# GpSimd sums the ranks of the match matrices by halves in a product-key expert retrieval

## The chip, the cores and the metric

One Trainium2 core runs the whole program as one launch. The metric is the time of one execution on the device in microseconds. The kernel before was run three times: median 3213.93 us, lowest 3206.36, highest 3214.76.

## The reference

The kernel computes one decoder layer for 1024 tokens of width 1024: gated linear attention and differential attention side by side, an output projection, and then a mixer that retrieves experts by product keys (PEER). Only the retrieval matters here. For each of 8 heads a token has two query halves; each is scored against 128 keys, the best 16 of both are kept, and of the sums of these two lists the best 16 pairs are kept again. What leaves this part is, for each token, head and pick, the two key numbers and a softmax weight:

```
s = einsum('thpd,hpkd->thpk', q, sub_keys)
s_top, i_top = top_k(s, 16)                  # two lists, p = 0, 1
cand_s = s_top[:, :, 0, :, None] + s_top[:, :, 1, None, :]
cand_i = i_top[:, :, 0, :, None] * 128 + i_top[:, :, 1, None, :]
best_s, best_pos = top_k(cand_s, 16)
idx = take_along_axis(cand_i, best_pos)      # which experts
g = softmax(best_s)
```

After that every token takes rows `idx` of the tables `u` and `v` (16384 x 1024 each), and its output is the sum of gelu(x . u) g v.

## The kernel before

The program is a row of stages, one after the other: `project_in`, `gla_states`, `gla_outputs`, `diff_attention`, `project_out`, `retrieve`, `spread_weights`, `experts`. Each has one instruction stream per engine, written out by hand, with counting semaphores between the engines; each engine works through its own stream in order. Each stage ends for all engines together.

The change lies in `retrieve` (L1353). It walks over the 8 heads, h = 2 hh + b; heads 0, 1 and 6, 7 are written out, heads 2 to 5 are a loop. All 1024 tokens are handled at once: 128 partitions x 8 tiles (NT) of tokens.

- TensorE, in `step` (L1475) for head h: transpose an expert tile (h-1,1), `queries(h+1)` and `scores(h+1)`, then the hidden products of two expert tiles of 128 experts for the tokens of six tiles (`E.hidden`, both halves of tile (h-1,1) and of tile (h,0)) with a transpose between. These tiles are work of a later stage, done early. The last step (head 7) has no queries or scores and does the tile (7,1) as well. Every product is three matmuls (L238 to L240) of float16 parts: high x high, low x high, high x low. So the low parts, `u_lo` for a tile and `w_lo` for the weights of a head, must be there first.
- ScalarE (L1549) copies and splits: the high part of each tile (L1309) and its full copy (L1311), the split of the next weights (L1528, L1530), queries and scores out of PSUM, gelu of the tiles (L1336), and the exponential of head h (L1576), which stands behind the gelu of tile (h-1,1).
- GpSimd (L1612) for head h: `u_lo` of tile (h-1,1) (`E.low`, L1317), `w_lo` of head h+2 (`low_w`, L1610; not in heads 6 and 7), `u_lo` of tile (h,0), then for both lists n = 0, 1 the multiply of the match matrix (L1628), then the weights (L1631). All in this order.
- VectorE (L1693) for head h: the best 16 of both lists (`top16`: MAX8, FIND_INDEX8, MATCH_REPLACE8), the 62 candidate sums (L1705; kept in 64 columns a tile of tokens), the best 16 of these, `shifted` (L1716, which releases the exponential), arithmetic that turns a position among the candidates into the ranks of the two keys (L1721 to L1746), the softmax sum (L1748, waits for the exponential), and `find` (L1742).

How a rank becomes a key number: `find` compares the rank of each pick with 0 to 15 and leaves a match matrix `match[:, n]` of 16 x 128 float16 values a partition, with a 1 where the rank agrees. GpSimd multiplies it by the 16 key numbers of the list (`top_f`), so one of the 16 planes holds the key number and the others 0. The sum over the 16 planes is the key number. VectorE makes this sum with `index_sum` (L1684), a reduction over a strided view, for the head before, in the middle of its own head (L1728); after the last head it makes the two sums of head 7 at once (L1761).

The planes are free again for the next `find` when `index_done` says so (L1741). At the end TensorE waits for all sums and all weights (L1511, L1512), transposes the three picked lists of six tiles of tokens (L1519), ScalarE copies them out (L1601), and the stage ends. VectorE puts together the row numbers of the other two tiles (L1764).

`Chain` (L68) is a helper: `link` issues an instruction, counts it on a semaphore and lets the same engine wait for it.

Of the kernel before, what the change touches and what calls it, by code (L numbers as in the profile page):

```python
# [27 lines left out]
ALU = mybir.AluOpType  # L28
ACT = mybir.ActivationFunctionType
AX = mybir.AxisListType  # L30

P = 128
# [3 lines left out]
NT = SEQ // P  # L36
# [10 lines left out]
PEER_H, NKEYS, QDIM, TOPK = 8, 128, 256, 16  # L47
# [13 lines left out]
BASE = 64  # L61
# [41 lines left out]
def lanes(ap, *shape):  # L103

    axis = shape[0]
    return ap.unsqueeze(axis).broadcast_to(list(shape[1:]))
# [1246 lines left out]
def retrieve(nc, io, T):  # L1353
# [3 lines left out]
    with ExitStack() as ctx:  # L1357
# [13 lines left out]
        top_f = S.sb("top_f", [P, 2, NT, 2, TOPK], F16)  # L1371
# [10 lines left out]
        weight = S.sb("weight", [P, NT, TOPK])  # L1382
        total = S.sb("total", [P, NT])
        carrier = S.sb("carrier", [1, 5])
        match = S.sb("match", [P, 2, TOPK, NT * TOPK], F16)
        picked = [S.sb(f"picked{n}", [P, NT, PICKS]) for n in range(3)]
        bank = [S.ps(f"bank{r}", [P, 4, NKEYS]) for r in range(4)]
# [17 lines left out]
        matched = S.sem("matched")  # L1405
        index_done = S.sem("index_done")
# [197 lines left out]
        @block.gpsimd  # L1604
        def _(pool):
            E.prime_gpsimd(pool)

            def low_w(h, slot):
                pool.wait_ge(w_hi_done, h + 1)
                nc.gpsimd.tensor_tensor(w_lo[slot][:], w_in[:], w_hi[slot][:], ALU.subtract).then_inc(w_lo_done, 1)  # L1610

            def step(hh, b, first=False, last=False):  # L1612
                h = 2 * hh + b
                if not (first and b == 0):
                    E.low(pool, h - 1, 1)
                else:
                    E.low(pool, h, 0)
                if not last:
                    low_w(h + 2, b)
                if not (first and b == 0):  # L1620
                    E.low(pool, h, 0)
                if last and b:
                    E.low(pool, h, 1)
                for n in range(2):

                    pool.wait_ge(found, 2 * h + n + 1)
                    got = match[:, n].rearrange("p a (t k) -> p a t k", t=NT)
                    nc.gpsimd.tensor_tensor(got, got, top_f[:, b, :, n, :].rearrange("p t a -> p a t").unsqueeze(  # L1628
                        3).broadcast_to([P, TOPK, NT, TOPK]), ALU.mult).then_inc(matched, 1)
                pool.wait_ge(total_done, h + 1)  # L1630
                nc.gpsimd.tensor_tensor(picked[2][:, :, bass.ds(h * TOPK, TOPK)], weight[:],  # L1631
                                        lanes(total[:], 2, P, NT, TOPK), ALU.mult).then_inc(weight_done, 1)

            low_w(1, 1)
            for b in range(2):
                step(0, b, first=True)
            with pool.Fori(1, PAIRS - 1) as hh:
                for b in range(2):
                    step(hh, b)
            for b in range(2):  # L1640
                step(PAIRS - 1, b, last=True)

        @block.vector
        def _(dve):
            dve.sem_inc(index_done, BASE)
            dve.wait_ge(w_hi_done, 1)
            nc.vector.scalar_tensor_tensor(w_lo[0][:], w_in[:], S_W, w_hi[0][:], ALU.mult,
                                           ALU.subtract).then_inc(w_lo_done, 1)
# [31 lines left out]
            def hold(c):  # L1680

                c.step(nc.vector.tensor_copy(carrier[:, 4:5], T.iota[0:1, 0:1]))

            def index_sum(h, n):  # L1684

                dve.wait_ge(matched, 2 * h + n + 1)
                out = picked[n][:, :, bass.ds(h * TOPK, TOPK)]
                nc.vector.tensor_reduce(out, match[:, n].rearrange("p a (t k) -> p t k a", t=NT), AX.X,
                                        ALU.add).then_inc(index_done, 1)

            STEPS = 152

            def step(hh, b, first=False):  # L1693
                h = 2 * hh + b
                c = Chain(dve, vec_step, STEPS * h)
                if not (first and b == 0):
                    c.wait()
                dve.wait_ge(s_out, 4 * h + 4)
                hold(c)
                top16(c, [[(s[:, t, m, :], s2[:, t, m, :], top[:, t, m, :], top_i[:, t, m, :]) for t in range(NT)]  # L1700
                          for m in range(2)])
                nc.vector.tensor_copy(top_f[:, b], top_i[:]).then_inc(s_used, 1)
                at = 0
                for a, n, width in PAIRINGS:
                    c.step(nc.vector.tensor_tensor(  # L1705
                        cand[:, :, at:at + n * width].rearrange("p t (a b) -> p t a b", a=n),
                        top[:, :, 0, a:a + n].unsqueeze(3).broadcast_to([P, NT, n, width]),
                        top[:, :, 1, 0:width].unsqueeze(2).broadcast_to([P, NT, n, width]), ALU.add))
                    at += n * width
                c.wait()  # L1710
                hold(c)
                top16(c, [[(cand[:, t, :], cand2[:, t, :], best[:, t, :], pos[:, t * TOPK:(t + 1) * TOPK])
                           for t in range(g * NT // 2, (g + 1) * NT // 2)] for g in range(2)])
                if not (first and b == 0):
                    dve.wait_ge(weight_done, h)
                nc.vector.tensor_tensor(weight[:], best[:], best[:, :, 0:1].broadcast_to([P, NT, TOPK]),  # L1716
                                        ALU.subtract).then_inc(shifted, 1)

                c.step(nc.vector.tensor_scalar(part[:, 0, :], pos[:], 3, None, ALU.logical_shift_right))  # L1721
                c.step(nc.vector.tensor_scalar(part[:, 1, :], pos[:], 2, None, ALU.logical_shift_right))
                c.step(nc.vector.tensor_copy(pos_f[:], pos[:]))
                c.wait()
                c.step(nc.vector.tensor_scalar(row[0][:], part[:, 0, :], -1.0, 0.0, ALU.add, ALU.max))
                if not (first and b == 0):
                    for n in range(2):
                        index_sum(h - 1, n)  # L1728
                c.wait()
                c.link(nc.vector.scalar_tensor_tensor(row[1][:], part[:, 1, :], -6.0, row[0][:], ALU.add, ALU.max))  # L1730
                c.link(nc.vector.scalar_tensor_tensor(row[2][:], pos_f[:], -48.0, row[1][:], ALU.add, ALU.max))
                c.step(nc.vector.tensor_scalar(start[0][:], row[2][:], 8.0, 8.0, ALU.mult, ALU.add))
                c.step(nc.vector.tensor_scalar(start[1][:], row[2][:], 4.0, 24.0, ALU.mult, ALU.add))
                c.step(nc.vector.tensor_copy(part_f[:, 0, :], row[2][:]))
                c.wait()
                c.step(nc.vector.scalar_tensor_tensor(start[2][:], row[2][:], 16.0, start[0][:], ALU.mult, ALU.min))
                c.step(nc.vector.scalar_tensor_tensor(start[3][:], row[2][:], 48.0, start[1][:], ALU.add, ALU.min))
                c.wait()

                def find(n):  # L1740
                    dve.wait_ge(index_done, BASE + 2 * h)  # L1741
                    nc.vector.tensor_tensor(match[:, n], lanes(part_f[:, n, :], 1, P, TOPK, NT * TOPK), ranks[:],  # L1742
                                            ALU.is_equal).then_inc(found, 1)

                c.link(nc.vector.tensor_tensor(start[4][:], start[2][:], start[3][:], ALU.min))
                c.link(nc.vector.tensor_tensor(part_f[:, 1, :], pos_f[:], start[4][:], ALU.subtract))  # L1746
                dve.wait_ge(weighted, h + 1)
                c.link(nc.vector.tensor_reduce(total[:], weight[:], AX.X, ALU.add))  # L1748
                nc.vector.reciprocal(total[:], total[:]).then_inc(total_done, 1)
                for n in range(2):  # L1750
                    find(n)
                assert c.n == STEPS, c.n

            dve.wait_ge(ranks_done, 1)
            for b in range(2):
                step(0, b, first=True)
            with dve.Fori(1, PAIRS) as hh:
                for b in range(2):
                    step(hh, b)
            for n in range(2):  # L1760
                index_sum(PEER_H - 1, n)  # L1761
            dve.wait_ge(index_done, BASE + 2 * PEER_H)
            dve.wait_ge(weight_done, PEER_H)
            nc.vector.scalar_tensor_tensor(T.row_index[:], picked[0][:, 0:NS, :], float(NKEYS), picked[1][:, 0:NS, :],  # L1764
# [571 lines left out]
def hybrid_block(nc, io):  # L2336
    dense = nc.dram_tensor("dense_weights", [NTB, NKEYS, NKEYS * TB], F32, kind="Internal").ap()
    kept = nc.dram_tensor("early_tiles", [N_EARLY * NKEYS, DSEQ], F32, kind="Internal").ap()
    with ExitStack() as whole, ExitStack() as peer, ExitStack() as out:
# [22 lines left out]
        with ExitStack() as picks:  # L2362
            S = Space(nc, picks, "p")
            T.picked_all = S.sb("picked_all", [P, 3 * DSEQ])
            T.picked_t = [T.picked_all[:, n * DSEQ:(n + 1) * DSEQ] for n in range(3)]
            stage(nc, retrieve, io, T)
            peer.close()
            T.first = allocate_first(Space(nc, whole, "x"))
            stage(nc, spread_weights, io, T)
# [26 lines left out]
```

## Time and profile before

| | |
|---|---|
| median of three runs | 3213.93 us |
| the profiled execution | 3208.9 us |
| its span (first to last instruction) | 3207.2 us |
| TensorE busy | 3043.3 us, 95% |
| VectorE busy | 2321.1 us, 72% |
| GpSimd busy | 1279.3 us, 40% |
| ScalarE busy | 1004.6 us, 31% |
| `retrieve` in it | about 704 to 1078 us |

The profile is of one execution. Its times are in microseconds from the start of the span unless marked ns. Engines are PE (TensorE matmuls), PEld (its weight loads), DVE (VectorE), ACT (ScalarE), POOL (GpSimd), SP (SyncE). PEclk is the clock that was granted to TensorE, 1.00 being full speed. Spans on POOL are rough. Tiles of `retrieve` carry the prefix r_; tiles that several stages use carry p_ or x_. The stage's scores lie in `p_picked_all`.

### The profile page before, as it was taken

What the parts mean: (1) busy time and instruction counts of PE and PEld (TensorE: products, weight loads), DVE (VectorE), ACT (ScalarE), POOL (GpSimd) and SP (SyncE); (2) the same over time, 40 slices, a digit from 0 to 9 for tenths busy, and PEclk for the clock granted to TensorE, in tenths of its full rate; (3) what the DMA queues carried; (4) which work ended last, traced back from release to release, by engine and by line L of the source; (5) the groups of instructions that cost most, each with busy time, mean ns of one, the idle gap of its engine ahead of it and who ended that gap; (6) DMA issues with size and microseconds to landing.
All of it is one profiled execution on the core that took longest, in us unless ns stands there. A gap on an engine that the chain in (4) does not pass through costs nothing. (4 is left out here: it accounts for less than half of the span.)

```text
span 3207.2 us, 49336 instructions
## 1 busy us (share of the span) xinstructions
PE 3043.3 (95%) x17450; PEld 1711.2 (53%) x17450; DVE 2321.1 (72%) x4680; ACT 1004.6 (31%) x1471; POOL 1279.3 (40%) x899
## 2 busy tenths in 40 slices
PE   8898889889999699999969999999999999999999
PEld 4444645445555477777635555555555554444444
DVE  3234465438999666666558888888888888999996
ACT  4322255323343355555411222222222222222221
POOL 1021111002443212212156666666655555555662
PEclk9999567899999799999989999999999999999999
DMA  3210010121121244555488888878888888888884
GB/s 106 70 40 0 14 40 1 34 79 55 64 73 52 93 175 186 196 196 185 171 283 287 271 292 280 274 272 289 287 275 274 272 273 287 303 305 292 309 293 174
DMA packets 256174, 594.91 MB, mean 185 GB/s; under 512 B 20768, under 2 KB 127408, under 8 KB 252976
## 3 DMA queue, kind: packets, MB, share of 16 engines
q1 hardware_dynamic: 180016, 318.63, 29.3%
q0 software_dynamic: 73728, 268.47, 23.7%
q10 hardware_dynamic: 2304, 6.29, 0.6%
q8 instruction: 59, 0.97, 0.1%
q14 instruction: 67, 0.55, 0.1%
HBM read 513.63 MB, written 79.69 MB: 185 GB/s over the span
## 5 line engine op out<-in xcount | busy, mean ns | idle before, releaser
L238 PE MATMUL f_y<-f_v_hi,f_a_hi 128*128 128x512 f16 x1536 | 583.5, 380 | 9.5 <-DVE p_h L2212 9.5
L239 PE MATMUL f_y<-f_v_lo,f_a_hi 128*128 128x512 f16 x1536 | 583.3, 380 | 0.0
L240 PE MATMUL f_y<-f_v_hi,f_a_lo 128*128 128x512 f16 x1536 | 583.3, 380 | 0.0
L2179 POOL DMA_INDIRECT f_rows<-in_peer_u,p_row_index x256 | 355.9, 1390 | 207.0 <-DVE f_rows L2220 124.4
L2179 POOL DMA_INDIRECT f_rows<-in_peer_v,p_row_index x256 | 310.9, 1215 | 280.7 <-DVE p_h L2230 252.4
L2220 DVE SCALAR_TENSOR_TENSOR f_rows<-f_rows,p_xs 128x1024 f32<-128x1024 f32 x256 | 379.8, 1517 | 46.5 <-DMA f_rows<-in_peer_u,p_row_index 46.5
L2230 DVE SCALAR_TENSOR_TENSOR p_h<-f_rows,f_row_a,p_h 128x1024 f32<-128x1024 f32 x256 | 394.3, 1540 | 17.6 <-DMA f_rows<-in_peer_v,p_row_index 10.8
L2212 DVE SCALAR_TENSOR_TENSOR p_h<-f_y,p_h 128x512 f32<-128x512 f32 x384 | 262.9, 685 | 109.5 <-PE f_y L240 107.5
L2190 POOL TENSOR_TENSOR f_v_lo<-f_v_in,f_v_hi 128x1024 f16<-128x1024 f32 x128 | 283.6, 2216 | 145.0 <-ACT f_v_hi L2154 143.7
L238 PE MATMUL f_hid<-p_act_hi,x_u_hi 128*128 128x384 f16 x1008 | 330.5, 328 | 2.0 <-DVEq L2197 2.0
L239 PE MATMUL f_hid<-p_act_lo,x_u_hi 128*128 128x384 f16 x1008 | 330.3, 328 | 0.0
L240 PE MATMUL f_hid<-p_act_hi,x_u_lo 128*128 128x384 f16 x1008 | 330.1, 327 | 0.0
L1829 DVE TENSOR_TENSOR e_right<-p_iota,p_picked_all 128x512 f16<-128x512 f32 x192 | 138.3, 720 | 181.6 <-PE e_tab L1851 181.6
L1317 POOL TENSOR_TENSOR e_u_lo<-e_u_all,e_u_hi 128x1024 f16<-128x1024 f32 x48 | 106.5, 2219 | 404.0 <-ACT e_u_all L1311 404.0
L238 PE MATMUL e_hid<-p_act_hi,e_u_hi 128*128 128x384 f16 x768 | 251.4, 327 | 4.5 <-POOL e_u_lo L1317 4.5
L238 PEld LDWEIGHTS f_y<-f_v_hi,f_a_hi 128*128 128x128 f16 x1536 | 150.4, 98 | 194.2 <-DVE p_h L2212 17.8
L239 PE MATMUL e_hid<-p_act_lo,e_u_hi 128*128 128x384 f16 x768 | 251.4, 327 | 0.0
L240 PE MATMUL e_hid<-p_act_hi,e_u_lo 128*128 128x384 f16 x768 | 251.4, 327 | 0.0
L240 PEld LDWEIGHTS f_y<-f_v_hi,f_a_lo 128*128 128x128 f16 x1536 | 150.5, 98 | 181.8 <-issue 1.1
L239 PEld LDWEIGHTS f_y<-f_v_lo,f_a_hi 128*128 128x128 f16 x1536 | 150.5, 98 | 176.5 <-issue 0.8
L2161 ACT ACTIVATE f_a_hi<-x_gel 128x768 f16<-128x768 f32 x128 | 107.7, 841 | 327.1 <-DVE x_gel L2254 327.1
L2154 ACT ACTIVATE f_v_hi<-f_v_in 128x1024 f16<-128x1024 f32 x128 | 134.8, 1053 | 193.4 <-DMA f_v_in<-in_peer_v 177.3
(311 smaller groups left out, 5461.4 us busy)
## 6 DMA issues: line engine op xcount, KB each, us to landing
f_v_in<-in_peer_v SPq DMA_DIRECT2D x128, 512.0 KB, 5.2
dense_weights<-e_stage SPq DMA_DIRECT2D x24, 2048.0 KB, 8.7
f_g_in<-dense_weights SPq DMA_DIRECT2D x32, 1536.0 KB, 15.6
x_u_in<-in_peer_u SPq DMA_DIRECT2D x64, 512.0 KB, 4.9
e_u_in<-in_peer_u SPq DMA_DIRECT2D x48, 512.0 KB, 4.1
x_gel<-early_tiles SPq DMA_DIRECT2D x64, 384.0 KB, 3.4
early_tiles<-e_gel SPq DMA_DIRECT2D x48, 384.0 KB, 2.5
a_w_in<-in_w_in SPq DMA_DIRECT2D x24, 512.0 KB, 3.8
```

Of the source, the lines that this page charges most:

```text
L238: pe.matmul(out, a_hi, b_hi, start=first, stop=False)
L239: pe.matmul(out, a_hi, b_lo, start=False, stop=False)
L240: return pe.matmul(out, a_lo, b_hi, start=False, stop=last)
L1317: self.nc.gpsimd.tensor_tensor(self.u_lo[b][:], self.u_all[:], self.u_hi[b][:], ALU.subtract).then_inc(self.u_lo_done, 1)
L1829: nc.vector.tensor_tensor(right[r][:], lanes(T.iota[:], 1, P, BANK_T, P), lanes(key1_t[:, toks], 2, P, BANK_T, P), ALU.is_equal)
L2154: nc.scalar.activation(v_hi[g][j][:], v_in[m % 2][:], ACT.Copy).then_inc(v_hi_done, 1)
L2161: nc.scalar.activation(a_hi[g][j][:], gel[m % 2][:], ACT.Copy).then_inc(a_hi_done, 1)
L2179: nc.gpsimd.indirect_dma_start(out=rows[q % ROWS][:], out_offset=None, in_=table, in_offset=bass.IndirectOffsetOnAxis(ap=T.row_index[:, ti ...
L2190: nc.gpsimd.tensor_tensor(v_lo[g][j][:], v_in[m % 2][:], v_hi[g][j][:], ALU.subtract).then_inc(v_lo_done, 1)
L2212: nc.vector.scalar_tensor_tensor(T.h[:, NS + t, cols], y[k % 2][:], 1.0 / S_A, T.h[:, NS + t, cols], ALU.mult, ALU.add).then_inc(y_added, 1)
L2220: nc.vector.scalar_tensor_tensor(row, row, 1.0, T.xs[:, tile, :], ALU.mult, ALU.mult, accum_out=row_hid[:, tile, pick:pick + 1]).then_inc( ...
L2230: nc.vector.scalar_tensor_tensor(T.h[:, tile, :], row, row_a[:, tile, pick:pick + 1], T.h[:, tile, :], ALU.mult, ALU.add).then_inc(row_use ...
```

## The change

VectorE's `index_sum` is gone, from the middle of each head and from the end. GpSimd, after each multiply, adds the upper half of the 16 planes to the lower half: 8 planes onto 8, 4 onto 4, 2 onto 2, each in place in float16, and then the last two planes into `picked[n]` in float32. That is 1024, 512, 256 and 128 elements a partition. Between them GpSimd waits for its own result each time, counted on `matched`, which nobody else reads any more. `index_done` is now counted up by GpSimd, and its start value is set there too. The multiply itself, `find`, the waits for `index_done` and all other streams are as they were.

```diff
+        SUMS = 4
         match = S.sb("match", [P, 2, TOPK, NT * TOPK], F16)
@@ gpsimd
+            pool.sem_inc(index_done, BASE)
+
             def step(hh, b, first=False, last=False):
@@
                     pool.wait_ge(found, 2 * h + n + 1)
                     got = match[:, n].rearrange("p a (t k) -> p a t k", t=NT)
-                    nc.gpsimd.tensor_tensor(got, got, top_f[:, b, :, n, :].rearrange("p t a -> p a t").unsqueeze(
-                        3).broadcast_to([P, TOPK, NT, TOPK]), ALU.mult).then_inc(matched, 1)
+                    c = Chain(pool, matched, SUMS * (2 * h + n))
+                    c.link(nc.gpsimd.tensor_tensor(got, got, top_f[:, b, :, n, :].rearrange("p t a -> p a t").unsqueeze(
+                        3).broadcast_to([P, TOPK, NT, TOPK]), ALU.mult))
+                    for rest in (8, 4, 2):
+                        c.link(nc.gpsimd.tensor_tensor(match[:, n, 0:rest], match[:, n, 0:rest],
+                                                       match[:, n, rest:2 * rest], ALU.add))
+                    assert c.n == SUMS
+                    nc.gpsimd.tensor_tensor(picked[n][:, :, bass.ds(h * TOPK, TOPK)],
+                                            *(match[:, n, a, :].rearrange("p (t k) -> p t k", t=NT) for a in range(2)),
+                                            ALU.add).then_inc(index_done, 1)
                 pool.wait_ge(total_done, h + 1)
@@ vector
-            dve.sem_inc(index_done, BASE)
@@
-            def index_sum(h, n):
-
-                dve.wait_ge(matched, 2 * h + n + 1)
-                out = picked[n][:, :, bass.ds(h * TOPK, TOPK)]
-                nc.vector.tensor_reduce(out, match[:, n].rearrange("p a (t k) -> p t k a", t=NT), AX.X,
-                                        ALU.add).then_inc(index_done, 1)
@@
-                if not (first and b == 0):
-                    for n in range(2):
-                        index_sum(h - 1, n)
@@
-            for n in range(2):
-                index_sum(PEER_H - 1, n)
             dve.wait_ge(index_done, BASE + 2 * PEER_H)
```

## Rows read from the trace of the kernel before

**Rows 1.** The page: its head line, and TensorE's line of part 1.

```profile
span 3207.2 us, 49336 instructions
...
PE 3043.3 (95%) x17450; PEld 1711.2 (53%) x17450; DVE 2321.1 (72%) x4680; ACT 1004.6 (31%) x1471; POOL 1279.3 (40%) x899
```

**Rows 2.** Waits of TensorE, 736 to 1060: us in total, times, longest us.

```profile
PE r_hid L238 <- POOL r_u_lo L1317: 7.8, 5, 6.2
PE r_hid L238 <- ACT r_gel L1336: 2.1, 4, 0.5
```

**Rows 3.** Busy time by window: length, then PE, PEld, DVE, ACT, POOL; PEclk.

```profile
854.00:896.00 42.00, 41.47 (x240) 24.01 (x239) 39.42 (x227) 17.09 (x21) 18.25 (x8) 1.00 0.22 70
...
1058.00:1074.00 16.00, 0.19 (x1) 0.19 (x2) 11.62 (x14) 1.59 (x2) 8.89 (x3) 0.56 0.06 25
```

**Rows 4.** Timeline of VectorE: start, duration, operation; first heads, and head 7.

```profile
736.00 0.14 DVE L1682 COPY r_carrier<-p_iota 1x1 f32<-1x1 f32 x1 [26.03 <-ACT p_picked_all L1546]
...
769.62 0.13 DVE L1682 COPY r_carrier<-p_iota 1x1 f32<-1x1 f32 x1
...
1059.29 0.29 DVE L1746 TENSOR_TENSOR r_part_f<-r_pos_f,r_start 128x128 f16<-128x128 f32 x1
1059.89 0.28 DVE L1748 TENSOR_REDUCE r_total<-r_weight 128x8 f32<-128x128 f32 x1 [0.31 <-ACT r_weight L1576]
...
1066.39 3.61 DVE L1688 TENSOR_REDUCE r_picked<-r_match 128x128 f32<-128x2048 f16 x1 [3.72 <-POOL r_match L1628]
1070.18 3.57 DVE L1688 TENSOR_REDUCE r_picked<-r_match 128x128 f32<-128x2048 f16 x1 [0.18 <-POOL r_match L1628]
```

**Rows 5.** Timeline of ScalarE: the exponentials of heads 5, 6 and 7.

```profile
973.65 0.31 ACT L1576 ACTIVATE r_weight<-r_weight 128x128 f32<-128x128 f32 x1
...
1015.88 0.31 ACT L1576 ACTIVATE r_weight<-r_weight 128x128 f32<-128x128 f32 x1
...
1059.55 0.31 ACT L1576 ACTIVATE r_weight<-r_weight 128x128 f32<-128x128 f32 x1
```

**Rows 6.** Timeline of TensorE: starts after queries, around head 6's wait, the end.

```profile
793.23 0.33 PE L238 MATMUL r_hid<-p_act_hi,r_u_hi 128*128 128x384 f16 x1
...
1004.81 0.33 PE L238 MATMUL r_hid<-p_act_hi,r_u_hi 128*128 128x384 f16 x1
...
1021.87 1.04 PE L1301 MATMUL r_u_ps<-p_ident,r_u_in 128*128 128x128 f32 x8
1029.08 0.50 PE L238 MATMUL r_hid<-p_act_hi,r_u_hi 128*128 128x384 f16 x1 [6.17 <-POOL r_u_lo L1317]
...
1073.81 3.77 PE L1519 MATMUL r_bank<-p_ident,r_picked 128*128 128x128 f32 x18 [16.48 <-DVE r_picked L1688]
```

**Rows 7.** Timeline of GpSimd: the pair of multiplies of heads 0, 6, 7.

```profile
768.64 8.55 POOL L1628 TENSOR_TENSOR r_match<-r_match,r_top_f 128x2048 f16<-128x2048 f16 x2 [22.65 <-DVE r_match L1742]
...
1018.04 8.54 POOL L1628 TENSOR_TENSOR r_match<-r_match,r_top_f 128x2048 f16<-128x2048 f16 x2 [4.04 <-DVE r_match L1742]
1026.54 0.40 POOL L1631 TENSOR_TENSOR r_picked<-r_weight,r_total 128x128 f32<-128x128 f32 x1
1026.90 2.12 POOL L1317 TENSOR_TENSOR r_u_lo<-r_u_all,r_u_hi 128x1024 f16<-128x1024 f32 x1
...
1061.62 8.53 POOL L1628 TENSOR_TENSOR r_match<-r_match,r_top_f 128x2048 f16<-128x2048 f16 x2 [12.32 <-DVE r_match L1742]
```

**Rows 8.** Prices: L1628 in 1060:1070 (ns min/median/max), and groups by line.

```profile
L1628 POOL TENSOR_TENSOR r_match<-r_match,r_top_f x2: 3827/4282/4737, 1061.6 to 1066.3; 128x2048 f16<-128x2048 f16 x2
...
L1688 DVE TENSOR_REDUCE r_picked<-r_match 128x2048 f16 x12 | 43.8, 3690 | 0.0
...
L1610 POOL TENSOR_TENSOR r_w_lo<-x_w_peer,r_w_hi 128x2048 f16<-128x2048 f32 x7 | 28.5, 4075 | 21.2 <-ACT r_w_hi L1530 21.2
...
L351 POOL TENSOR_TENSOR a_rstd<-a_rstd,p_mhalf 128x1 f32<-128x1 f32 x8 | 4.4, 553 | 0.7
```

**Rows 9.** Windows, columns as in rows 3: TensorE as it resumes in head 6.

```profile
1029.00:1032.00 3.00, 2.92 (x10) 1.37 (x11) 3.00 (x21) 0.00 (x0) 0.02 (x1) 0.50 0.00 0
1032.00:1035.00 3.00, 3.00 (x19) 1.82 (x18) 3.00 (x21) 0.00 (x0) 0.00 (x0) 0.88 0.03 5
```

## The prediction

> **What bounds the kernel now.** I read the page first for scale: the span is 3207.2 us and TensorE is busy for 95% of it [rows 1]. The edit lies in one stage only (`retrieve`, about 704 to 1078 us), so the share says little about it, and I went to that stage. The question there is which of three engines sets the pace of a head: VectorE (top-16 and index arithmetic), TensorE (query projection, scores, two expert tiles), or GpSimd.
>
> The waits of TensorE between 736 and 1060 us come first. It waits for GpSimd's `u_lo` 7.8 us in all, and 6.2 of these are one single wait [rows 2]. The window of a middle head has 41.47 us of matmuls in 42 us [rows 3]: TensorE has no room. Two successive exponentials on ScalarE, which are queued behind TensorE's tiles of the head before, are 1015.88 - 973.65 = 42.2 us apart [rows 5]. This is the period of a head. VectorE's first head, the one without sums of an earlier head, takes 769.62 - 736.00 = 33.6 us [rows 4]. With two sums of 3.69 us each [rows 8] its head is 41.0 us, that is 1.2 us shorter than TensorE's. So VectorE starts behind, catches up by about 1 us a head, and from head 5 on it stands at L1748 waiting for the exponential, as in head 7, where `part_f` is ready at 1059.29 + 0.29 = 1059.58 and the reduction starts at 1059.89, 0.03 us after the exponential's end at 1059.86 [rows 4, 5]. GpSimd works for a head in blocks, with holes between them (4.04 us before the pair of head 6, 22.65 before that of head 0) [rows 7].
>
> Two places of the stage have no slack, and the reader is to see both. First, head 6: TensorE has no queries left to compute for a head 8, finishes the transpose that starts at 1021.87 and then stands until 1029.08 for `u_lo` of the tile of head 6 [rows 6]. GpSimd produces that tile at 1026.90 for 2.12 us, directly behind its two multiplies (1018.04, 8.54 us) and the weight multiply [rows 7]. Second, the end: from the start of GpSimd's multiplies of head 7 at 1061.62 [rows 7] to TensorE's first transpose of the picked lists at 1073.81 [rows 6] nothing but this chain runs; TensorE is busy 0.19 of 16 us [rows 3].
>
> **The change, part by part.** *Removed:* 16 reductions on VectorE, 3.69 us each, 59 us in all [rows 8]. Fourteen of them sit inside heads 1 to 7, 7.4 us a head. From head 5 on VectorE already waits for the exponential; for heads 1 to 4 it is late, but whom does it hold up? The `found` flags go to GpSimd, which is idle there; ScalarE's exponential waits for `shifted`, which is given before the sums; TensorE's waits name no VectorE work [rows 2]. I cost the relief of VectorE at nothing: it turns into waiting at L1748. The last two reductions are on the path (1066.39 and 1070.18, 3.6 us each) [rows 4]; the end of the last one is what the transposes wait for.
>
> *Added on GpSimd, for each of 16 lists:* adds over 1024, 512, 256 and 128 elements a partition (1920 elements in all), and four waits of GpSimd on its own results. The trace shows no such add. The nearest row is the multiply at the same place, float16 in and out, 2048 elements: 3.83 us when it runs second of a pair, 4.74 when it runs first, beside VectorE's second comparison [rows 8]. The small end is the weight multiply, 128 elements in 0.40 us [rows 7]. A line through 3.83 and 0.40 gives (3.83 - 0.40) / 1920 = 1.79 ns an element and 0.17 us an instruction. The four adds are then 1920 x 1.79 ns + 4 x 0.17 us = 4.1 us. A wait on an own result costs 0.09 us (0.7 us of idle time for 8 at L351) [rows 8], four of them 0.36. So S, the price of one list's sum on GpSimd, is 4.5 us. From the float32 subtraction of 2048 in 4.07 us [rows 8] the same line gives 4.65. Lower end: adds of contiguous float16 twice as fast per element, 1.7 + 0.7 + 0.36 = 2.8. Upper end: all four slowed as the first multiply of a pair is against the second (4.74 / 3.83 = 1.24), 5.1 + 0.36 = 5.5. I take 4.5, since the multiply reads and writes the same tile in the same type.
>
> The Trainium skill (GPSIMD Engine Reference, section 3.1) states 4497 ns for a float32 add of 2048 elements; by the row here a two-input float32 operation of that size takes 4.07. By the page's rate S would be about 1920 x 2.2 ns + 0.36 + a start each, 5.0 us, and the whole change 2 us dearer than I say.
>
> *Where it is queued:* GpSimd runs in order. Behind the new adds of head h stand the weight multiply, `u_lo` of tile (h,1), `w_lo` of head h+3 and `u_lo` of tile (h+1,0). All come 2S = 9 us later. For a head of the loop this is covered: in head 0 the pair starts at 768.64 [rows 7], plus 8.9 as now (1026.90 - 1018.04), plus 9.0, plus 2.12 for `u_lo` makes 788.6, and TensorE takes that tile at 793.23 [rows 6], so 4.6 us are left. In head 5 the pair starts 1.8 us after its exponential's end (973.96), at 975.7; `u_lo` is there at 995.8, and TensorE wants it at 1004.81 [rows 5, 6]. SyncE's load of the next weights waits for `w_lo` and comes 9 us later too; they are split only in the step after, most of a head away. The cover is TensorE's queries and scores for the following head; if that were gone, the delay of up to 9 us would be paid in every head.
>
> In head 6 it is gone. The pair would start at the same time (its exponential ends at 1016.19 in any case; VectorE being early gives 0.1 us). `u_lo` would start at 1018.0 + 8.86 + 8.96 = 1035.8, and TensorE would go on at 1038.0 in place of 1029.08: 2S - 0.1 = **+8.9 us**. Everything that follows in the stage, down to the exponential of head 7 (1059.55 [rows 5]), hangs on TensorE and shifts with it; VectorE is ready 7.4 us earlier than now and covers nothing of that.
>
> In the end chain there are now 12.19 us from the pair's start (1061.62) to the transposes (1073.81). After the change: 8.5 for the pair, 2S = 9.0, the weight multiply 0.4, which used to run under VectorE's reduction, and 0.05 of hand-over: 17.9. That is **+5.7 us**.
>
> *Clock.* TensorE's granted clock is 0.50 for the 3 us in which it resumes at 1029.08 after its 6.2 us stand and 0.88 in the 3 us after [rows 9], so it resumes at the 1.2 GHz level and gets 2.4 GHz back about 3.5 us later. It will stand 15 us instead. It pays the slow start already; I add 0.3 us, with 0 to 1.5 as bounds. In the later stages the work is shifted, not altered: 0.
>
> Sum: 8.9 + 5.7 + 0.3 = +14.9 us, or 4S - 3.1 in general. Against the profiled execution (3208.9 us) that is 3223.8, and against the median of the runs shown (3213.9, 5 us above the profiled one) 3228.8.
>
> **Rivals.** *(a) VectorE sets the pace and the relief counts.* For it: VectorE is busy 39.42 of 42 us in a middle head [rows 3], and loses 7.4. Then seven heads would be 7.4 shorter, 52 us, less 14.9: about 3177. Against it: TensorE is busy 41.47 of the same 42 us, so no head can get much below 41.5. It decides only if a head of TensorE takes less than VectorE's 41.0 us. The Trainium skill (VectorE: DVE Perf Modes, "Rules for kernel authors") calls `tensor_reduce` the slowest operation of VectorE and advises restructuring it away. The row bears out the price (3.69 us, three times a comparison of that size), but not a gain from it here.
>
> *(b) The adds are quick.* Contiguous float16 at half the price per element, S = 2.8: 4 x 2.8 - 3.1 = +8, so 3222, within 0.3%. For: the multiply reads a repeated operand, the adds do not. Against: float32 and float16 cost nearly the same (4.07 and 3.83) [rows 8].
>
> *(c) The adds are slowed by VectorE.* The multiply that runs beside VectorE's comparison takes 4.74 instead of 3.83 [rows 8]. If this meets all the adds, S = 5.5 and the sum is 4 x 5.5 - 3.1 = +19: 3233. Against: the second multiply runs beside the top-16 search, as most of the adds will, and keeps 3.83; at the end VectorE is idle. The Trainium skill (GPSIMD Engine Reference, section 1) says the two engines share SBUF interfaces and collide where VectorE uses two of them, by two SBUF inputs among others; by it the adds beside the search run free, as in my sum.
>
> *(d) Head 6 costs nothing.* Should TensorE's 6.2 us stand really come from the transpose's copy on ScalarE and not from GpSimd, the sum is the end alone: +5.7, 3219.6. Against: matmuls resume 0.06 us after GpSimd's `u_lo` ends (1026.90 + 2.12) [rows 6, 7].
>
> **Chances and range.** The forecast 0.70, (a) 0.02, (b) 0.10, (c) 0.10, (d) 0.05; 0.03 for a larger loss, such as costlier waits on own results, of which 16 lie on the path. A measurement of this kernel tells about 0.3% (9.6 us) from no change. The forecast is 5 us past that bound and the runs shown spread by 8 us, so some of its mass is within it: slower 0.80, same 0.18, faster 0.02. The range takes in S from 3 to 5.5 and 3 us of scatter either way: 3216 to 3238.
>
> **What would show it.** In the profile after: the adds about 2.0, 1.1, 0.6 and 0.4 us; TensorE's one wait for `u_lo` in head 6 at 15 us in place of 6.2, with the other heads' waits unchanged; exponentials still 42.2 us apart up to head 6; VectorE idle about 8 us a head at L1748; 17.9 us from the last pair's start to the first transpose; every later stage as long as now. I am wrong if heads 1 to 5 get shorter, if GpSimd's `u_lo` is late there too, or if the adds don't lie between 2.8 and 5.5 us a list.

## The result and the profile after

Before: 3213.44 us median (3199.36 to 3215.76, 7 runs). After: 3225.77 (3220.64 to 3231.56, 7 runs). The ratio is 1.0044 with a 95% interval of 1.0030 to 1.0058: slower by about 14 us (10 to 19). Forecast was 3228.8 in 3216 to 3238.

The profiled execution took 3220.6 us. Its span is 3218.9 us, 11.7 us more than the one before. To split this I count within each trace from the start of head 0's pair of multiplies on GpSimd, since the untouched stages ahead scatter: that pair starts at 763.17 and not at 768.64 [rows 7], 5.5 us early. From there to the first transpose of the picked lists it is 1084.11 - 763.17 = 320.9 us, before 305.2: +15.8. From that transpose to the end of the span it is 1.4 us more than before. 15.8 - 5.5 + 1.4 = 11.7.

GpSimd after, timeline (start, duration, operation), heads 6 and 7:

```profile
1012.53 4.75 POOL L1632 TENSOR_TENSOR r_match<-r_match,r_top_f 128x2048 f16<-128x2048 f16 x1 [3.95 <-DVE r_match L1742]
...
1030.73 2.12 POOL L1317 TENSOR_TENSOR r_u_lo<-r_u_all,r_u_hi 128x1024 f16<-128x1024 f32 x1
...
1065.74 4.74 POOL L1632 TENSOR_TENSOR r_match<-r_match,r_top_f 128x2048 f16<-128x2048 f16 x1 [12.32 <-DVE r_match L1742]
...
1075.11 3.83 POOL L1632 TENSOR_TENSOR r_match<-r_match,r_top_f 128x2048 f16<-128x2048 f16 x1
```

These answer to [rows 7]. In head 6 `u_lo` now starts 18.20 us after the pair's start, before 8.86. One list's sum S lasts from 1065.74 + 4.74 = 1070.48 to 1075.11, 4.63 us. (S is the prediction's name for it.) Its four adds, in groups by line (busy, mean ns):

```profile
L1635 POOL TENSOR_TENSOR r_match<-r_match 128x1024 f16<-128x1024 f16 x16 | 34.0, 2123 | 1.3
...
L1635 POOL TENSOR_TENSOR r_match<-r_match 128x512 f16<-128x512 f16 x16 | 18.4, 1152 | 1.3
...
L1635 POOL TENSOR_TENSOR r_match<-r_match 128x256 f16<-128x256 f16 x16 | 10.7, 668 | 1.3
...
L1638 POOL TENSOR_TENSOR r_picked<-r_match 128x128 f16 x8 | 3.4, 425 | 1.4 <-POOL r_match L1635 1.4
```

TensorE after, timeline, the two starts that answer to [rows 6]:

```profile
1032.91 0.50 PE L238 MATMUL r_hid<-p_act_hi,r_u_hi 128*128 128x384 f16 x1 [15.43 <-POOL r_u_lo L1317]
...
1084.11 4.08 PE L1520 MATMUL r_bank<-p_ident,r_picked 128*128 128x128 f32 x18 [22.65 <-POOL r_picked L1642]
```

The stand in head 6 grew from 6.17 to 15.43 us, and the chain from head 7's pair to the transposes from 12.2 to 1084.11 - 1065.74 = 18.4. Windows of TensorE as it resumes (columns as in [rows 9]):

```profile
1032.00:1035.00 3.00, 2.09 (x7) 1.04 (x8) 2.93 (x20) 0.00 (x0) 0.85 (x1) 0.50 0.00 0
1035.00:1038.00 3.00, 3.00 (x14) 1.53 (x12) 3.00 (x34) 0.00 (x0) 0.00 (x0) 0.64 0.02 5
```

These two windows begin 0.9 us before TensorE resumes, those of [rows 9] 0.1 us before. In windows that begin with it, 1032.9 to 1035.9 and on to 1038.9, the granted clock is 0.50 and 0.79, where it was 0.50 and 0.88.

VectorE after: its wait for the exponential, and its group of the candidate sums, which the change doesn't touch:

```profile
DVE r_total L1748 <- ACT r_weight L1577: 41.0, 6, 17.6
```

```profile
L1708 DVE TENSOR_TENSOR r_cand<-r_top 128x128 f32<-128x128 f32 x16 | 20.0, 1251 | 0.0
```

VectorE now waits for the exponential, 41.0 us in all. But its candidate sums of this shape take 1251 ns each on the mean, where the kernel before has this line:

```profile
L1705 DVE TENSOR_TENSOR r_cand<-r_top 128x128 f32<-128x128 f32 x16 | 4.5, 282 | 0.0
```

I had not looked for that, and it turned out to matter (fourth experiment).

### The profile page after: what moved, and what is told of

The parts are those of the page before. It is cut to its first block and busy times, and to the rows that moved or that the text cites. A ratio compares the mean times of both kernels' runs of the same rounds, so it can differ in the third digit from the quotient of the medians.

```text
span 3218.9 us, 49400 instructions
## 1 busy us (share of the span) xinstructions
PE 3031.7 (94%) x17450; PEld 1705.0 (53%) x17450; DVE 2284.8 (71%) x4664; ACT 1004.4 (31%) x1471; POOL 1346.5 (42%) x963
## 3 DMA queue, kind: packets, MB, share of 16 engines
q0 software_dynamic: 73728, 268.47, 23.6%
```

## The experiments

All ratios are against the kernel before, run on the same chip. "Stage" is head 0's pair to the first transpose in the profile of one execution, "stand" TensorE's wait for `u_lo` in head 6, "end" head 7's pair to the first transpose; all in us. The experiments e4, e5 and e8 had four executions each, the other experiments ten to twelve. The intervals of neighbouring kernels overlap, so steps of a few us are read from the stage.

| kernel | ratio, 95% | stage | stand | end |
|---|---|---|---|---|
| before | | 305.2 | 6.2 | 12.2 |
| after | 1.0044 (1.0030 to 1.0058) | 320.9 | 15.4 | 18.4 |
| e1_last_sum_dve | 1.0033 (1.0019 to 1.0047) | 314.8 | 15.5 | 12.2 |
| e2_low_between | 1.0025 (1.0013 to 1.0036) | 311.8 | 6.6 | 18.4 |
| e3_both | 0.9996 (0.9984 to 1.0008) | 305.6 | 6.6 | 12.2 |
| e4_spare_reduce | 1.0101 (1.0078 to 1.0124) | 341.3 | 23.6 | 18.4 |
| e8_w_low_later | 1.0068 (1.0052 to 1.0085) | 324.5 | 19.2 | 18.4 |
| e5_adds_twice | 1.0101 (1.0081 to 1.0121) | 334.9 | 15.4 | 18.4 |
| e9_halves_on_dve | 0.9999 (0.9990 to 1.0008) | 304.9 | 6.1 | 12.0 |
| e6_best | 0.9981 (0.9972 to 0.9990) | 300.4 | 4.4 | |

**The last head's sums back on VectorE.**

The main lines of the edit; in head 7 GpSimd makes the multiply only.

```diff
+                    if last and b:
+                        c.step(mult)
+                        continue
...
@@ vector, at the end
+            for n in range(2):
+                index_sum(PEER_H - 1, n, SUMS * 2 * (PEER_H - 1) + n + 1)
```

> The changed kernel, but the two sums of head 7 are VectorE's reductions again; heads 0 to 6 keep GpSimd's adds. Theory (two exposed places, 4S - 3.1): the end chain, from the start of head 7's pair of multiplies to the first transpose, falls from 18.4 us back to 12.2; the stand of TensorE in head 6 stays at 15.4 us. Time about 6.2 us under the changed kernel, some 9 over the kernel before. Rival (the loss sits in the end chain alone, head 6's wait is something else): as fast as the kernel before. Rival (the loss is spread over the heads): less than 3 us under the changed kernel.

The stage shortens by 6.2 us, the end returns to 12.2, the stand stays. Both rivals fall: the loss is neither in the end alone nor spread over the heads.

**`u_lo` between the lists of head 6.**

```diff
                 for n in range(2):
+                    if last and b == 0 and n == 1:
+                        E.low(pool, h, 1)
```

(and no longer at the start of head 7's step, which the cut leaves out).

> The changed kernel with one instruction of GpSimd moved: in head 6 u_lo of tile (6,1) stands between the two lists instead of behind both. Theory: list 0 ends 4.74 + 4.63 = 9.4 us after the pair's start, u_lo lasts 2.1, so TensorE resumes 11.6 us after the pair's start (20.4 in the changed kernel, 11.0 in the kernel before); its stand falls from 15.4 to about 6.7 us. End chain unchanged at 18.4. Time about 8.8 us under the changed kernel, some 7 over the kernel before. Rival (the stand comes from ScalarE's copies of the tile or from the clock): it stays near 15 us and the time doesn't move.

TensorE's stand falls from 15.43 to 6.62 us, the stage by 9.2. The line of TensorE's timeline in this kernel:

```profile
1030.95 0.50 PE L238 MATMUL r_hid<-p_act_hi,r_u_hi 128*128 128x384 f16 x1 [6.62 <-POOL r_u_lo L1317]
```

One move of one instruction takes away three fifths of the loss: it was the place in GpSimd's queue, not the work as such.

**Both together.**

> Both edits of the two runs before together: head 7's sums on VectorE, u_lo of tile (6,1) between the lists of head 6. VectorE is still relieved of 12 of its 14 inner sums. Theory: head 6 costs 0.6 us more than in the kernel before, the end chain the same, all other heads are set by TensorE, so the time is that of the kernel before plus 0.6 us (within 2). Rival (VectorE's relief is worth something and the two exposed places hid it): faster than the kernel before, by up to 52 us if VectorE paced the heads.

The stage is 0.4 us longer than before, and the ratio of the times is 0.9996 (0.9984 to 1.0008). GpSimd makes 14 of 16 sums here and VectorE only the 2 of head 7, so all 14 inner sums are off VectorE (not 12, as I wrote). So VectorE's relief, as it stands beside GpSimd's adds, is worth nothing, and the two exposed places are the whole loss.

**What the relief is worth by itself.** The changed kernel, with two reductions of the old size put back on VectorE in heads 1 to 7:

```diff
                 c.step(nc.vector.tensor_scalar(row[0][:], part[:, 0, :], -1.0, 0.0, ALU.add, ALU.max))
+                for n in range(2):
...
+                        c.step(nc.vector.tensor_reduce(scrap[:, n], ranks[:].rearrange("p a (t k) -> p t k a", t=NT),
+                                                       AX.X, ALU.add))
```

> The changed kernel with two reductions of the same size put back on VectorE at the old place in heads 1 to 7 (from the constant ranks tile into a spare tile; result unused). GpSimd's adds stay. It measures what VectorE's relief is worth by itself. Theory: TensorE sets the period of a head at 42.3 us, VectorE's head is 41.0 us with them, so the time is that of the changed kernel (within 1 us) and VectorE's waits for the exponential fall from 41 us to under 2. Rival (the relief does pay, and the loss would have been greater without it): up to 7.4 us slower for each head, or a few us if only heads 1 to 4, where VectorE is behind, count.

My theory failed. The stage is 20.3 us longer than in the changed kernel. The exponentials of heads 2 to 5 are 45 us apart (847.12, 892.13, 937.28, 982.25 in ScalarE's timeline): VectorE sets the pace, with a head of 45 us, though its work is that of the kernel before, where a head takes about 41. Its lateness reaches TensorE through GpSimd's pair: TensorE stands for `u_lo` five times for 1.3 to 2.5 us between 879 and 1015 us, where in the changed kernel no stand outside head 6 is over 0.5 us. VectorE's timeline and GpSimd's, in heads 2 and 4, show where 4 us went:

```profile
834.51 0.33 DVE L1706 CAST r_top_f<-r_top_i 128x256 f16<-128x256 uint32 x1
834.76 4.77 DVE L1709 TENSOR_TENSOR r_cand<-r_top 128x128 f32<-128x128 f32 x4
...
925.27 3.62 DVE L1706 CAST r_top_f<-r_top_i 128x256 f16<-128x256 uint32 x1
928.81 0.89 DVE L1709 TENSOR_TENSOR r_cand<-r_top 128x128 f32<-128x128 f32 x4
```

```profile
834.64 4.13 POOL L1612 TENSOR_TENSOR r_w_lo<-x_w_peer,r_w_hi 128x2048 f16<-128x2048 f32 x1
...
924.66 4.08 POOL L1612 TENSOR_TENSOR r_w_lo<-x_w_peer,r_w_hi 128x2048 f16<-128x2048 f32 x1
```

Four candidate sums that take 0.89 us take 4.77 when GpSimd's `w_lo` runs: it started 0.12 us ahead of them and ended at 838.77. Two heads on it is the cast that begins inside `w_lo` (3.62 us, ending as `w_lo` does), and the sums behind it take 0.89 again. Whichever of these VectorE operations starts first inside `w_lo` stands until GpSimd's instruction is over. In the kernel before, `w_lo` of head 1's step runs at 779.6, nine microseconds ahead of the candidate sums (789.06), and the two don't meet. The 9.3 us of adds moved `w_lo` onto them. The trace of the kernel before did hold the sign, in head 7: its cast (1038.25) took 1.95 us and not 0.29, ending 0.16 us after GpSimd's `u_lo` (1037.92 + 2.12), and its `shifted` (1048.27) took 1.18 us beside the `u_lo` that starts at 1047.17.

**Moving `w_lo` away.** To separate this from a VectorE that is simply slow:

```diff
-                if not last:
-                    low_w(h + 2, b)
                 if not (first and b == 0):
                     E.low(pool, h, 0)
+                if not last:
+                    low_w(h + 2, b)
```

on top of e4_spare_reduce (head 0 as it was).

> The kernel with the spare reductions on VectorE (e4_spare_reduce, 18 us slower than the changed kernel), with one instruction of GpSimd moved: w_lo of head h+2 now comes behind u_lo of tile (h,0) and not ahead of it. In e4_spare_reduce VectorE's first candidate sums or the cast ahead of them lasted as long as GpSimd's w_lo instruction beside them (4.77 us for four sums that take 0.89), which made VectorE's head 45.1 us and so longer than TensorE's 42.3. Theory (the two engines stop each other on a shared way into SBUF, and it is this overlap that costs): the four sums take 0.9 us again, VectorE's head is 41 us, the exponentials are 42.3 us apart again, and the time is 15 to 20 us under e4_spare_reduce, near the changed kernel. Rival (VectorE's spare work alone makes it the slower engine): no change against e4_spare_reduce.

The candidate sums take 282 ns again, the exponentials are 42.3 us apart again (846.40, 888.70, 931.05, 973.39), and the stage is 16.8 us shorter. The overlap, not VectorE's own work, made e4 slow. The remaining 3.6 us over the changed kernel are the stand in head 6 (19.2 against 15.4): GpSimd's pair of head 6 starts 5.8 us after the start of its exponential and not 2.1, as VectorE reaches `find` about 4 us late. The trace shows where VectorE loses the time in which it would catch up. In its new place `w_lo` meets the next two-input operation, the one behind the reductions; VectorE and GpSimd in head 3:

```profile
889.46 1.48 DVE L1739 SCALAR_TENSOR_TENSOR r_row<-r_part,r_row 128x128 f32<-128x128 uint32 x1
```

```profile
886.70 4.09 POOL L1612 TENSOR_TENSOR r_w_lo<-x_w_peer,r_w_hi 128x2048 f16<-128x2048 f32 x1
```

That operation usually takes 0.29 us; in heads 1, 2, 3 and 5 it takes 1.01, 1.67, 1.48 and 0.93, ending each time 0.1 to 0.2 us after `w_lo`. These are 3.9 us together, the size of the lag, though no run moved `w_lo` away from this operation too.

**How far the loop covers.** The adds are made twice in heads 0 to 5, once into a spare tile. By S that is 12 x 4.63 = 56 us more on GpSimd:

> The changed kernel with every chain of adds made twice in heads 0 to 5 (once into a spare tile), so GpSimd has 2 x 4.63 = 9.3 us more work a head there; heads 6 and 7 as they were. It measures the cover in the loop. Theory: u_lo of tile (h,1) is then ready 17.75 + 9.3 + 2.1 = 29.1 us after the pair's start. TensorE wants it 29.1 us after it in heads 1 to 5 (24.6 in head 0), so head 0 loses 4.6 us and the others under 1 each: 5 to 9 us over the changed kernel for 56 us of added work. Rival (GpSimd's work in the loop is not covered, every microsecond counts): +56 us. Rival (covered much further): 0.

The stage is 14.0 us longer than in the changed kernel, between theory and rival and nearer to the theory, which was too low. From the first exponential to the second it is 48.5 us, before 40.4: TensorE stood 5.5 us for `u_lo` of head 0 (I said 4.6) and resumed at 798.6. Its granted clock was 0.50 from 798.5 to 801.5 and 0.63 from 801.5 to 804.5, so it ran at half speed for about 5 us; by my estimate from these figures that costs another 2.6 us, a term that the expectation lacked. The other heads take 1.0 to 1.3 us more each. The cover is real: 56 us of added work cost 14. And it is finite: what the change leaves of it, by the prediction 9 us a head and 4.6 in head 0, is used up here.

**The adds on VectorE.** The kernel before with the same adds by halves in `index_sum`, so VectorE is relieved and GpSimd does nothing more. The last add, into `picked[n]`, is left out here:

```diff
+                c = Chain(dve, halved, 3 * (2 * h + n))
+                for rest in (8, 4, 2):
+                    c.link(nc.vector.tensor_tensor(match[:, n, 0:rest], match[:, n, 0:rest],
+                                                   match[:, n, rest:2 * rest], ALU.add))
```

> The kernel before with each of VectorE's 16 reductions replaced by the same adds by halves, on VectorE and at the same places; GpSimd as in the kernel before. It relieves VectorE of about 4.3 us a head without one instruction more on GpSimd. From e6_best, where these adds took 2.36 + 0.49 us for two lists, one list should take about 1.6 us with its waits, against 3.69. Theory (TensorE sets the period, only the last list's sum lies on the path): the end chain falls from 12.2 to 10.1 us, the exponentials stay 42.3 us apart, TensorE's stand in head 6 stays at 6.2; time 2 us under the kernel before, which the measurement can hardly tell from none. Rival (VectorE's relief counts, and GpSimd's adds had eaten it): 4.3 us in each of seven heads, 30 us under the kernel before.

No rival gain: the exponentials stay 42.3 us apart and VectorE waits 27.1 us for them. The stage and the ratio (0.9999, 0.9990 to 1.0008) agree: relief alone is worth nothing here. But the 2 us at the end did not come either, only 0.3 in the stage. VectorE's timeline at the end:

```profile
1062.24 5.17 DVE L1690 TENSOR_TENSOR r_match<-r_match 128x1024 f16<-128x1024 f16 x3 [3.72 <-POOL r_match L1629]
...
1067.65 1.47 DVE L1690 TENSOR_TENSOR r_match<-r_match 128x1024 f16<-128x1024 f16 x3
```

The same three adds take 1.47 us alone and 5.17 beside GpSimd's second multiply. VectorE's reduction, one tensor in, did not mind it: 3.61 us there [rows 4] against 3.69 elsewhere. So the faster sum lost most of its gain to the overlap.

**A version that treats both places.** The kernel before, with `u_lo` between the lists of head 6, and head 7 done wholly by VectorE (multiply and adds by halves, GpSimd idle):

```diff
-                for n in range(2):
+                for n in range(0 if last and b else 2):
@@ vector, at the end, in place of the two index sums
...
+                c.step(nc.vector.tensor_tensor(got, got, top_f[:, 1, :, n, :].rearrange("p t a -> p a t").unsqueeze(
+                    3).broadcast_to([P, TOPK, NT, TOPK]), ALU.mult))
+            for rest in (8, 4, 2):
+                for n in range(2):
+                    dve.wait_ge(halved, c.n - 1)
+                    c.step(nc.vector.tensor_tensor(match[:, n, 0:rest], match[:, n, 0:rest],
+                                                   match[:, n, rest:2 * rest], ALU.add))
...
```

> The kernel before (VectorE sums in heads 0 to 6, no adds on GpSimd) with the two exposed places treated. In head 6, u_lo of tile (6,1) between the two lists: it can start when ScalarE's copy is there (1025.0 in place of 1026.9), 1.9 us earlier. In head 7 VectorE does all of both lists, the multiply (about 1.2 us each, as its comparison of that size) and the adds by halves (together 3 us for both lists), GpSimd none: from the end of the first comparison to the first transpose 6.7 us in place of 12.2. Theory: 7.4 us under the kernel before, ratio 0.9977. Rival (the end of the stage is held by something else, such as the gelu tiles' stores): under 2 us.

It is faster than the kernel before: 3204.6 us against 3210.9, ratio 0.9981 (0.9972 to 0.9990). The stage is 4.8 us shorter where I expected 7.4. The stand gave 1.8 of its 1.9 us, but TensorE ran slow for longer after it: in the two 3 us windows from its resumption the granted clock was 0.50 and 0.65, where it had been 0.50 and 0.88 [rows 9], and by head 7's exponential 0.7 us of the gain was gone. From that exponential to the first transpose it is 10.6 us and not 14.3, so the end gave 3.7 of 5.5. VectorE's timeline there shows why it gave less:

```profile
1058.90 4.49 DVE L1766 TENSOR_TENSOR r_match<-r_match,r_top_f 128x2048 f16<-128x2048 f16 x2
1063.32 2.36 DVE L1771 TENSOR_TENSOR r_match<-r_match 128x1024 f16<-128x1024 f16 x6
1065.59 0.49 DVE L1775 TENSOR_TENSOR r_picked<-r_match 128x128 f32<-128x128 f16 x2
```

VectorE's multiply with the repeated operand takes 2.25 us a list, not the 1.21 of its comparison, so the two multiplies cost 2.1 us more than I said, a little over what is missing there. The Trainium skill (VectorE: DVE Perf Modes, "What auto-detection actually checks") lets a two-source operation run at the double rate only if every tensor is 16-bit with a step of one. The two rows agree with it: the comparison's operands have that step, the multiply's repeated one has not. The adds of both lists are 2.85 us, where the two reductions took 7.2 and GpSimd's adds 9.3.

## Why the prediction was right, and where not

- **Pace of a head: TensorE.** Shown. From head 1 to head 6 the exponentials are 42.2 to 42.4 us apart before, after, in e3 and in e9.
- **Head 6, +8.9 us.** Measured from head 0's pair, TensorE resumes at 269.7 and not at 260.4: +9.3. S was 4.63 and not 4.5. e2 shows the place by moving it.
- **The end, +5.7 us.** 18.4 for 12.2: +6.2, of which the larger S gives about half of the excess. e1 takes it away.
- **Clock, +0.3 us.** From TensorE's resumption to head 7's pair it is 32.83 us, before 32.54: +0.3. The granted clock was 0.50 and then 0.79 in the 3 us windows from there, where it had been 0.50 and 0.88.
- **Sum.** The stage is +15.8 us, forecast +14.9. The median is 3 us under the forecast; the executions after scatter by 11 us, those before by 16.
- **Price of an add.** 2.12, 1.15, 0.67 and 0.43 us, forecast 2.0, 1.1, 0.6, 0.4. Rival (b), quick adds, is out. So is (c) as put: no add was slowed, the longest of 1024 elements took 2.13 us. The rate of the Trainium skill (GPSIMD Engine Reference, section 3.1) would have given S = 5.0, an estimate; the measured 4.63 lies between it and the 4.5 of the line through this kernel's rows.
- **The step that failed: VectorE is relieved at no cost to it.** I followed what is queued behind GpSimd's adds, and whether `w_lo` comes in time for those who wait for it, but not what `w_lo` meets on VectorE once it is 9 us later. The first operation that meets it takes 3.9 us longer in heads 1, 2, 3 and 5, where it is a candidate sum, and 3.3 in head 4, where it is the cast; heads 6 and 7 have no `w_lo`. So I forecast about 8 us of waiting a head at L1748, and it was none in head 1, 2.1 in head 2, 4.5 to 4.7 in heads 3 to 5 and 7.5 in head 6. The change's time doesn't show this, since the removed 7.4 us covered it; e4 shows it as 20 us when that cover is gone. That the zero for the relief held is therefore partly luck: I had left out a cost, and the same change happened to free more time than the cost took.
- **VectorE's slack before.** I read VectorE's head as 41.0 us, 1.2 under TensorE's, and said that it stands at L1748 from head 5 on. From L1748 to L1748 it takes 40.9 us in heads 2 and 3, but 43.1 in head 4, which begins with a gap of 2.1 us; heads 2 to 5 have a mean of 41.6. At L1748 the trace names a wait in head 7 alone, of 0.3 us. The slack was about half of what I said.
- **Rivals (a) and (d).** TensorE's 41.5 us of matmuls a head are the floor, as argued, and neither e3 nor e9 gains. The stand in head 6 does come from GpSimd: in e2 it falls by 8.8 us when `u_lo` alone is moved.

## What to carry to other kernels

Before moving work to an idle engine, list what is queued behind it there, find the one iteration in which the cover (here TensorE's queries for the next head) is missing, and place the urgent instruction ahead: that was worth 9 of 16 us. Work moved to GpSimd also shifts everything behind it in time against VectorE, so look which two-input operations of VectorE the shifted instructions will land on. And a reduction by halves is worth trying on VectorE itself: 1.4 us a list there with both lists in turn (e6), 1.8 for one list alone (e9), 3.7 as a reduction, 4.6 on GpSimd. But it can be stopped by GpSimd, where the reduction was not.

## What the runs showed of the hardware

A two-input operation on VectorE, or the cast of 256 values to float16, that starts while a GpSimd `tensor_tensor` runs stood until the GpSimd instruction was over: four candidate sums 4.77 for 0.89 us, the cast 3.62 for 0.29 (its usual price in the kernel before), three adds 5.17 for 1.47, a `scalar_tensor_tensor` 1.48 for 0.29. MAX8, FIND_INDEX8, MATCH_REPLACE8 and `tensor_reduce` kept their prices beside it. The other way round, GpSimd's first multiply takes 4.74 for 3.83 us; it starts while VectorE's second comparison runs.

The Trainium skill (GPSIMD Engine Reference, section 1) names such contention, for VectorE operations with two SBUF inputs or in a 2-port mode. The runs agree with it for two inputs; in which mode the cast ran, no run shows. They also show the size: nearly the whole length of the other engine's instruction can be lost.
